# Half groups among the panel tiles, the delta rule in halves, and small products placed anew in a hybrid decoder step on eight cores

**Profile.** One profiled execution on the slowest core, in us unless ns is written; L12 is line 12 of the kernel. 1 busy time (PEld: TensorE's weight loads), 2 busy tenths in 40 slices (PEclk: granted clock), 3 DMA queues, 4 the chain that ended last, 5 costly groups with the idle time before them and its releaser, 6 DMA issues.

```text
span 948.3 us, 9076 instructions; the slowest of 8 cores (937.5 to 948.3 us)
## 1 busy us (share of the span) xinstructions
PE 750.7 (79%) x3849; PEld 331.1 (35%) x3849; DVE 219.8 (23%) x476; ACT 95.1 (10%) x152; POOL 127.4 (13%) x181
## 2 busy tenths in 40 slices
PE   5889998999999899999879766666666666666664
PEld 4364473656556375666222111111111111111110
DVE  4764725466212122320531110000000000000003
ACT  2221112100000011330210000000000000000000
POOL 1215403124030330224500000000000000000000
PEclk9999997999999998999889999999999989999998
DMA  9989999595669979999999999999999999999994
GB/s 264 325 283 318 329 318 310 200 304 182 226 202 328 337 270 320 327 327 340 342 321 340 337 345 328 340 333 347 332 339 343 339 334 337 343 328 337 342 342 144
DMA packets 42733, 294.05 MB, mean 310 GB/s; under 512 B 5153, under 2 KB 5936, under 8 KB 7492
## 3 DMA queue, kind: packets, MB, share of 16 engines
q1 hardware_dynamic: 39861, 287.61, 90.5%
q10 hardware_dynamic: 2831, 5.86, 2.0%
HBM read 291.74 MB, written 1.70 MB: 309 GB/s over the span
## 4 chain that ended last, share of the span: by engine, by line
DMA 50%; PE 42%; DVE 4%; POOL 1%; ACT 1%; issue 1%; SPq 0%; DVEq 0%; POOLq 0%
DMA b<-in_w 50%; PE main L1254 33%; PE aux L1254 8%; DVE b L689 1%; DVE b L696 1%; PE aux L1311 1%; DVE b L692 1%; POOL b L419 0%; DVE b L703 0%; DVE b L1127 0%; POOL b L418 0%; DVE b L955 0%; SPq L317 0%; DVE b L1016 0%; ACT b L600 0%
## 5 line engine op out<-in xcount | busy, mean ns | idle before, releaser
L1254 PE MATMUL main<-b,b 128*40 128x512 f32 (+2 forms) x2752 | 662.6, 554 | 177.9 <-DMA b<-in_w 172.9
L1254 PEld LDWEIGHTS main<-b,b 128*40 128x40 f32 (+2 forms) x2752 | 256.6, 140 | 529.4 <-issue 255.4
L689 DVE TENSOR_TENSOR b<-b 104x512 f32<-104x512 f32 (+8 forms) x37 | 21.3, 577 | 326.8 <-ACT b L664 325.4
L1254 PE MATMUL aux<-b,b 32*32 32x32 f32 (+16 forms) x938 | 78.5, 254 | 12.2 <-DVEq L1135 3.4
L1254 PEld LDWEIGHTS aux<-b,b 32*32 32x32 f32 (+8 forms) x938 | 58.8, 138 | 53.0 <-issue 39.4
L416 POOL TENSOR_TENSOR b<-b,b 128x534 f32<-128x534 f32 x12 | 13.0, 1083 | 294.0 <-DVE b L689 293.9
L419 POOL TENSOR_TENSOR b<-b,b 128x534 f32<-128x534 f32 x36 | 49.4, 1373 | 2.8
L689 DVE TENSOR_TENSOR b<-b,b 128x528 f32<-128x528 f32 (+22 forms) x80 | 44.9, 563 | 14.6 <-DMA b<-in_x 9.0
L418 POOL TENSOR_TENSOR b<-b,b 128x534 f32<-128x534 f32 x36 | 39.9, 1108 | 2.8
L696 DVE SCALAR_TENSOR_TENSOR b<-b,b 128x534 f32<-128x534 f32 (+8 forms) x36 | 19.6, 566 | 26.8 <-ACT b L475 15.0
L671 ACT ACTIVATE b<-aux 128x320 f32<-128x320 f32 x8 | 3.5, 437 | 199.4 <-PE aux L1311 199.4
(11 more groups left out here) (119 smaller groups left out, 202.4 us busy)
## 6 DMA issues: line engine op xcount, KB each, us to landing
b<-in_w SPq DMA_DIRECT2D x272, 1024.0 KB, 31.5
b<-in_x SPq DMA_DIRECT2D x1, 1056.0 KB, 13.6
b<-in_pool_w ACTq DMA_DIRECT2D x1, 1024.0 KB, 12.8
b<-in_gates ACTq DMA_DIRECT2D x1, 1024.0 KB, 12.3
b<-in_x SPq DMA_DIRECT2D x2, 264.0 KB, 7.1
b<-in_x SPq DMA_DIRECT2D x1, 528.0 KB, 11.4
b<-in_s_in ACTq DMA_DIRECT2D x1, 512.0 KB, 16.9
out_p_out<-b ACTq DMA_DIRECT2D x2, 256.0 KB, 10.7
```

The source lines that it names most:

```text
L689: return dve.tensor_tensor(out, a, b, op)
L1254: return pe.matmul(out, a, b, start=start, stop=stop)
```

**Old kernel.**

| what | value |
|---|---|
| median of 3 runs | 941.85 us (941.09 to 958.47) |
| profiled execution: span of its slowest core, 4 | 948.3 us |
| TensorE busy | 750.7 us (79%) |
| VectorE, ScalarE, GpSimd busy | 219.8, 95.1, 127.4 us |
| DMA moved | 294.05 MB, mean 310 GB/s |
| share of weight loads in the chain that ended last | 50% |
| share of TensorE in that chain | 42% |

**Reference program.**

```python
xn = rmsnorm(x, norm_mix)
xl, gl, q, k, v, z, b_raw, a_raw, u_pool, g_lru, g_dn, g_pool = split_cols(xn @ w_in)
# RG-LRU: convolution of width 4, gates from 64x64 blocks, scan over time
xl, _ = causal_dwconv(xl, lru_buf, lru_conv_w, lru_conv_b)
h, h_last = rg_lru(xl, ...);  o_lru = h * gelu(gl)
# gated DeltaNet: convolution, silu, l2norm of q and k
qkv = silu(causal_dwconv(concat([q, k, v]), dn_buf, dn_conv_w))
# chunks of C tokens, 8 heads of 128
a_mat = eye(C) + where(strict, beta * decay * (k @ k.T), 0)
sol = triangular_solve(a_mat, concat([beta * v, beta * eg * k]))
w = uc - wkc @ s;  o = qg @ s + qk @ w;  s = gl * s + kd.T @ w      # per chunk
o_dn = rmsnorm_per_head(o) * dn_norm_w * silu(z)
# pooling over windows 2, 4, 8, 16, then 256x256 products per group
merged = sigmoid(g_lru) * (o_lru @ w_br_lru) + sigmoid(g_dn) * (o_dn @ w_br_dn) \
       + sigmoid(g_pool) * (o_pool @ w_br_pool)
x = x + merged @ w_out
x = x + square(relu(rmsnorm(x, norm_mlp) @ w_up)) @ w_down
y = rmsnorm(x, norm_final)
```

**Change tried.**

- The ring has 8 slots instead of 6, and the further slots start at other places of the stream (one at tile 31, most between 103 and 144; before: one at 89, then 102 to 135). The storage of several buffers is laid out anew for it.
- A group's two tiles no longer follow each other: after each half group come 5 panel tiles (first 16 halves) or 2 (last 8).
- The delta rule runs for heads 0 to 3, then for heads 4 to 7, with 5 steps each; the sample's steps of four heads are packed into 32-row quarters of one product.
- The 16-row elimination gets its rows by VectorE's stream shuffle instead of products with selector matrices.
- The LRU gates take two 64 x 64 quarters instead of a 128 x 128 block of half zeros; the four LRU convolutions move from GpSimd to VectorE; the LRU output is handed over in four parts.
- Pooling products take 40 rows stationary and 256 columns, with transposes around them.
- Sequence mask, norm weights and final gain are loaded as single rows and spread by products with ones. Input x is loaded from ScalarE's queue. The first tile comes in two loads, and the last down panel is cut by output columns.
- Each small product has a place in the stream, given by `to(place)`.

```diff
-RING = 6
+RING = 8
-ORDER = [step for i in range(12) for step in (("p", i), ("t", i))] + [("t", i) for i in range(12, UP)]
+PACE = [5] * 16 + [2] * 8
+def stream_order():
+    panels = [("t", i, t) for i in range(UP) for t in range(blocks_of("t", i)) if BR + 4 != i != BR + 5]
+    lru = [("t", BR + 4 + i, t) for i, t in ((0, 0), (0, 1), (1, 0), (1, 1), (0, 2), (1, 2), (0, 3), (1, 3))]
+    panels[-16:-16] = lru
+    order = []
+    for n, light in enumerate(PACE):
+        order.append(("p", n // 2, n % 2))
+        order += panels[:light]
+        del panels[:light]
+    order += panels
...
+FIRST_OF = {EARLY_SLOT: 31, POOL_SLOT: 103, HEAD_SLOT: 112, HEAD_SLOT2: 113, HEAD_SLOT3: 117, FRONT_SLOT: 119,
+            K_SLOT: 121, CONV_SLOT: 137, GATE_SLOT: 140, LRU_SLOT: 144}
...
+            def row_of(j):
+                n = 15 - j
+                return dve.stream_shuffle(ROWS[j % 2][:, 0:GB * n].rearrange("p (g x) -> p g x", x=n),
+                                          g3(D16[:], 16)[:, :, j + 1:16], [j] * 16 + [16 + j] * 16)
...
+            def lru_conv(j):
...
+                for m in range(2):
+                    o, x, k = XLC[j % 2][:, m * NC:(m + 1) * NC], m * SEQ_PAD, C_CW + (24 + 2 * j + m) * CW
+                    b = C_CB + 2 * j + m
+                    pad = PAD[j % 2]
+                    link(ts(o, pad[:, x:x + NC], PRM[:, k:k + 1], ALU.mult, PRM[:, b:b + 1], ALU.add))
+                    for w in range(1, CW):
+                        ins = stt(o, pad[:, x + w:x + w + NC], PRM[:, k + w:k + w + 1], o, ALU.mult, ALU.add)
...
-                t = 2 * (2 * j + m) + g
-                mm(ax(3, 0, NC), GWT[:, t * P:(t + 1) * P], XLC[j % 2][:, m * NC:(m + 1) * NC]).then_inc(gate_psum, 1)
+                for g in range(2):
+                    for r in (slice(0, 64), slice(64, P)):
+                        ins = mm(ax(2 + g, 0, NC)[r, :], w[r, g, r], x[r, :])
+                ins.then_inc(gate_psum, 1)
...
+            def last_tile(i, u):
+                w, o = slot_of(i), mb(2, u * P, P) if u < 3 else mb(3, 0, P)
+                for kb in range(8):
+                    if kb == 4 and u == 3:
+                        pe.wait_ge(tail_loaded, 16)
+                    for c in range(2):
+                        ins = mm(o[64 * c:64 * c + NT, :], HT[(NPANEL - 1) % 2][:, kb * NT:(kb + 1) * NT],
+                                 w[:, (2 * kb + c) * P:(2 * kb + c + 1) * P], kb == 0, kb == 7)
...
+            to(66)
+            merge_a()
+            to(67)
+            merge_a2()
...
+            to(77)
+            kd_t(2, USE_KD2)
+            dn_step(0, 0)
...
+            to(84)
+            out(0)
...
+            to(97)
+            vs_t(1, USE_VS1)
+            dn_step(1, 0)
...
+            to(103)
+            gates(0, 0)
...
```

More of the change, by code:

```diff
@@ new lines, in blocks_of @@
+def blocks_of(kind, i):
+    return (KW if kind == "d" or BR <= i < OUT else KD) // 2
+def stream_order():
[8 more added lines that the diff above has]
+    order += panels
+    for j in range(NPANEL + 1):
+        order += [("t", UP + j, t) for t in range(8)] if j < NPANEL else []
+        order += [("d", (j - 1, d), t) for d in range(2) for t in range(4)] if j else []
+    return order
@@ L314, in _ @@
         def _(sp):
[L315 to L325, removed]
+            sp.dma_start(ring[0][:, 0:PANEL], A["w"][0][:, 0:PANEL]).then_inc(head_loaded, 16)
+            sp.dma_start(ring[0][:, PANEL:TILE], A["w"][0][:, PANEL:TILE]).then_inc(ring_full[0], 16)
+            for i in range(1, NTILES):
                 s, _, before = PLAN[i]
@@ L328, in _ @@
                     sp.wait_ge(tile_used, before + 1)
[L329 to L339, removed]
+                if s == EARLY_SLOT and before is None:
+                    sp.wait_ge(rows_ready, 1)
+                    sp.wait_ge(ba_psum, 1)
+                    sp.wait_ge(q_raw, 1)
@@ new lines, in sample_values, with own_outputs @@
+            def sample_values(half):
+                act.wait_ge(sd_psum[half], 2)
+                act.wait_ge(clear_done, 1)
+                for q in range(4):
+                    r = slice(BL * q, BL * q + DT)
+                    ins = act.activation(VBD[half][r, q * P:(q + 1) * P], ax(3, half * P, P)[r, :], ACT.Copy)
+                ins.then_inc(sd_sb[half], 1)
+            def own_outputs(half):
+                act.wait_ge(o_psum, half + 1)
+                r = slice(0, 64) if half == 0 else slice(64, 104)
+                act.activation(O[r, :], ax(2)[r, :], ACT.Copy)
+                act.activation(OQ[r, :], ax(2)[r, :], ACT.Square).then_inc(o_copied, 1)
@@ L790, in rows @@
                 dve.sem_inc(row_in, 1)
+            def rows():
+                a = slice(64, BAROWS)
                 dve.wait_ge(row_exp, 1)
@@ new lines, in sample_evac @@
+            def sample_evac(half, s):
+                dve.wait_ge(sd_psum[half], s + 1)
+                if s == 0:
+                    v = VBS[:, half * P:(half + 1) * P]
+                    ins = stt(v, ax(3, half * P, P), BES[:, half:half + 1], v, ALU.mult, ALU.add)
+                else:
+                    for hh in range(4):
+                        h = 4 * half + hh
+                        e = EGO[:, h * NT + NT - 1:h * NT + NT]
+                        s_ = SIN[:, h * P:(h + 1) * P]
+                        ins = stt(s_, s_, e, ax(3, hh * P, P), ALU.mult, ALU.add)
+                ins.then_inc(sd_sb[half], 1)
@@ new lines, in _ @@
+            conv_in(0)
+            rows_in()
+            rows()
+            q_conv()
+            k_silu(0)
+            k_norm(0, 2)
+            q_silu()
+            columns()
+            sample_columns()
+            lambdas()
+            conv_in(1)
+            dve.wait_ge(beg_exp, 1)
+            ts(BEG[:], BEG[:], -1.0, ALU.mult)
+            link(ts(BES[:, 0:2], BES[:, 0:2], -1.0, ALU.mult))
+            q_norm()
+            k_silu(1)
+            k_norm(1, 4)
+            spread(0)
@@ new lines, in _ @@
+            spread(1)
+            triangle(0)
+            triangle(1)
+            spread(2)
+            spread(3)
+            conv_in(2)
+            triangle(2)
+            triangle(3)
+            k_silu(2)
+            k_norm(2, 5)
+            spread(4)
+            spread(5)
+            triangle(4)
+            dve.wait_ge(gsq, 1)
+            dve.wait_ge(aux_free, USE_GL + 1)
+            link(ts(GG[:], GG[:], 0.044715, ALU.mult, 1.0, ALU.add))
+            tt(GG[:], GG[:], GL[:], ALU.mult).then_inc(gin, 1)
@@ L1028, in _ @@
+            conv_in(3)
+            triangle(5)
+            dve.wait_ge(gth, 1)
+            link(stt(GL[:], GG[:], 1.0, GL[:], ALU.add, ALU.mult))
+            dve.wait_ge(aux_psum, USE_ROWS + 1)
+            dve.tensor_copy(MASK[:], ax(1, 0, NC))
+            link(dve.tensor_copy(DNW[:], ax(1, 384, P)))
+            dve.sem_inc(aux_free, 1)
+            k_silu(3)
+            k_norm(3, 6)
+            spread(6)
+            spread(7)
             triangle(6)
             triangle(7)
+            conv_in(4)
@@ new lines, in group_blocks, with before_panel @@
+                for kb in range(lo, hi):
+                    k = half * 8 + kb
+                    if g == 0 and k in part:
+                        pe.wait_ge(gx_ready, part.index(k) + 1)
+                    for m in range(2):
+                        ins = mm(mb(m, 0, N), w[:, kb * 256 + m * P:kb * 256 + (m + 1) * P], XG[:, k * N:(k + 1) * N],
+                                 k == 0, k == KD - 1)
+                if hi == 8:
+                    ins.then_inc(tile_used, 1)
+            def before_panel(n):
@@ L1294, in panel @@
                 if n >= 2:
                     pe.wait_ge(t_evac[n % 2], n // 2)
[L1296 to L1308 removed]
+                if n == 0:
+                    pe.wait_ge(psum_clear, 2)
@@ new lines, in panel_tile @@
+            def panel_tile(i, bank, stat, rows, first, last, k0):
+                w = slot_of(i)
+                for kb in range(2):
+                    for c in range(2):
+                        ins = mm(mb(bank)[64 * c:64 * c + rows, :], stat(k0 + kb), w[:, kb * PANEL + c * 512:kb * PANEL + (c + 1) * 512],
+                                 first and kb == 0, last and kb == 1)
+                ins.then_inc(tile_used, 1)
+            def last_tile(i, u):
[3 more added lines that the diff above has]
+                        pe.wait_ge(tail_loaded, 16)
+                    for c in range(2):
+                        ins = mm(o[64 * c:64 * c + NT, :], HT[(NPANEL - 1) % 2][:, kb * NT:(kb + 1) * NT],
+                                 w[:, (2 * kb + c) * P:(2 * kb + c + 1) * P], kb == 0, kb == 7)
+                ins.then_inc(tile_used, 1)
@@ new lines, in spread_gain, with to @@
+            def spread_gain():
+                pe.wait_ge(res_loaded, 48)
+                pe.wait_ge(r2_ready, 1)
+                for c in range(2):
+                    for r, n in ((0, 64), (64, 40)):
```

(258 more changed lines are left out.)

1172 lines of the change are left out of this document (543 added, 629 removed).

**Predicted.** The kernel was taken as bound by its weight stream where TensorE keeps up, with stalls in the front. 941.85 - 24 (front) - 4 (end) - 2 (fewer bytes) = 912 us; predicted 911 us, range 890 to 936 us.

**Effect.** The kernel now needs 4.5% less time.

The kernel after the change is faster: the ratio of its time to the kernel before is 0.955 (95% interval 0.952 to 0.958), some 899 us against 941 us, so 42.5 us less. The profiled execution spans 895.2 us on its slowest core, 5.

What follows compares the result with a forecast made beforehand.

Steps and rivals of the forecast that it cites:

- Where the time is lost: Weight stream, 166 to 285 us: full ring waits for slots a late TensorE frees, 38 us lost; last 48 us lose 14.
- the 24 us: Stream stall from 166 to 285 us: TensorE saving, ring slots and spread half groups together win back 24 of 38 us.
- TensorE saves 15 us, worth 15 us: TensorE in the front: smaller gates, four sample heads in one product and no row spreads save 15 us.
- the gates were not halved: LRU gates in the front: 64-row quarters should halve their 12.8 us of TensorE.
- Two more slots and an early one: Weight ring: two more slots and one from delta storage let TensorE be two to three tiles later, 6 to 9 us.
- Half groups "keep either side from waiting for bursts": Group tiles in the front: halves spread among light panels avoid waits for bursts; no size of its own.
- 4 us at the end: End of the kernel: last weights by columns and a smaller final gain give 4 us.
- The 2 us for 0.7 MB less: Weight stream: masks, norms and gain loaded as single rows save 0.7 MB, 2 us.
- VectorE off the path: LRU convolutions and two-stage delta rule lie off the path, with VectorE one quarter busy; no time counted.
- The route to a slower kernel that was named: Late delta-rule half and LRU chain on VectorE stall TensorE at placed products: 5 us added, about 945 us; slower 0.06.

**Why the forecast held, and which of its steps did not.**

The forecast was 911 us (890 to 936) and faster; the kernel took some 899 us, 42.5 us less where 31 had been forecast.

**The main cause.** The kernel streams its weights at 337 GB/s, and in the front, the part with the heavy tiles of keys, values and LRU input (group tiles), TensorE is late: such a tile takes it some 7 us, and the stream 3.1 us. The stream stops when the ring is full. From 24 to 427 us it stood still for 52 us before and for 14 us after, on the slowest cores; for 45 to 55 us and 5 to 15 us over all eight. The main cause of that is how the load is laid into the stream and buffered: two more slots, group tiles apart instead of side by side, and 10 instead of 8 light panel tiles for every group of keys and values. With the first two undone, and the third for four of the eight groups, and everything else of the change kept, the median core took 930.5 us instead of 893.2: 37 us were given back, against a gain of some 43 us on the same measure. Up to 9 of the 37 us can be waits for other engines, which that kernel has more of (some 23 us against 14 on the same cores). The shares of the three are not exact: going back to six slots alone cost 6.6 us and brought no waits with it; group tiles side by side alone cost 9.9 us, of which up to 6 can be added waits; and fewer light tiles between the groups cost some 10 us in the stretch where that can be told apart. Together these come to 26 us, some 20 us if all added waits are taken off, so it is shown that the layout carries about half of the 43 us or more, and its exact share stays open.

**Where the time is lost: right, but read too narrowly.** The forecast took the 38 us that the stream lost from 166 to 285 us and wanted 24 of them back. With the stall that moved to 285 to 332 us, 25 us net came back. That this met the 24 us is partly luck, as the steps below show. It left out the stretches with DMA shares of 0.93 to 0.96, ahead of it and inside it, and 0.79 at 332 us: 14 us more, which went too. That is the term that was mis-sized, and the reason that the gain was larger.

**TensorE saves 15 us, worth 15 us: right size, a price that holds in one order only.** The small products took 17 us less, though the gates were not halved (12.8 to 8.9 us). But 10.6 us of products added to the new kernel cost nothing that could be measured (0.8 us), and the same added to the old one cost 8.5 us. So TensorE time had a price of 0.8 of itself while the stream stood still behind it, and none once buffers and waits took it up; added to the gain of slots and spacing, as the forecast did, the 15 us are counted too high. No kernel took the small products alone back, so their own share of the gain is not shown. With the three stream parts undone 7 us of the gain were left, but there 15 us more of waits than in the old kernel stood against the saving.

**Two more slots and an early one: right.** Forecast were 6 to 9 us for all of them; taking the two away cost 6.6 us. The further slot that joins early was not tried by itself.

**Half groups "keep either side from waiting for bursts": a term without a number.** Taken back alone it cost 9.9 us, up to 6 us of it waits that the old places of the products brought. And the wider spacing, 8 more tiles' worth of light work each giving TensorE 3.1 - 1.8 = 1.3 us, was in the diff as 5 panel tiles a half and has no term in the sum; with the groups closer the stream lost 10.6 us more between 237 and 285 us.

**4 us at the end: the way that was meant is not there.** From the last products that waited for weights to the end it was 10.7 us before and 12.0 us after, on the slowest cores. Cutting the last panel by columns lets three quarters be added up early only if they land early, and on six of eight cores the third quarter was multiplied with the fourth right behind it. Yet the stream lost less in the last 48 us, 10 us instead of 14 on the slowest cores and 10.3 instead of 12.4 as the mean of all, so 2 to 4 us may have been won there; what brought them is open. This was read from the two traces and not tried by itself. The 2 us for 0.7 MB less (294.05 MB before, 293.33 after) cannot be told apart.

**VectorE off the path: nearly.** TensorE's waits for all but weights grew from 7.0 to 15.3 us between 24 and 427 us on core 1 (7.0 to 9.2 us and 12.6 to 16.3 us over all eight). They cost little here: 10.6 us of idle products added to the new kernel shortened them to 5.9 to 11.0 us and left the time as it was. The route to a slower kernel that was named, TensorE waiting at placed products, is what the kernel with its groups closer together ran into: 10.3 us in one wait for VectorE.

**What stays open.** The granted clock averaged some 0.978 in the old kernel and 0.986 in the new one. At 725 us of busy TensorE that is about 6 us of its time, an estimate; how much of it reached the end was not separated. Not tried either were the small products, the delta rule in halves, the places of the further slots and the new end, each by itself.

**What to carry to other kernels.**

When a kernel streams weights and one engine falls behind for a while, look first at the share of the DMA over all stretches, small dents too, and then count what the load looks like to the stream: slots, how many heavy tiles stand together, how many light ones between them. Before putting a price on time saved on the late engine, add as much idle work to it: 10.6 us cost 8.5 us in the old kernel and 0.8 us in the new one, so further savings there promise little, though none was tried. Work that is placed by position holds only for that spacing: with the groups moved closer, one of them waited 10 us until VectorE, busy with another chain, had copied its results out, and an edit that takes one part back may add waits, which have to be read before its cost is put down to that part.

**What the hardware showed.**

More work on TensorE came with a higher clock where it had been waiting in the new kernel. On core 1, between 237 and 285 us, it was busy 45.1 us at a granted clock of 0.96, a mixture of the levels 2.4 and 1.2 GHz; with idle products added it was busy 47.8 us at 1.00. The lowest stretch of the new kernel, 0.79 on core 5 at 237 us, follows one in which TensorE had been idle for 2.4 of 24 us. The Trainium skill, "TensorE: Matmul & The Clock Gate", section "HAM oscillation — how this bites in real kernels", describes a kernel in which waits between bursts of products send the clock to its lower level again and again; the trace agrees, 0.96 with the waits and 1.00 without them. The busy share of the same stretch does not decide it alone: in the old kernel core 6 was busy 47.7 of these 48 us at 0.91, and core 1 46.9 us at 1.00.
